# Attention of blocks 1 to 3 with one buffer of scores, the delta rule in four PSUM banks, and a copy of h in two banks for the expert dots

## The chip, the core and the metric

The kernel runs on one core of a Trainium2 chip. The metric is the time of one execution on the device in microseconds. Engines are named PE (matrix multiply), DVE (vector), ACT (scalar), POOL (GpSimd) and SP (sync). PE writes to PSUM, which has 8 banks of 512 fp32 per partition, called B[0] to B[7]. All data are fp32.

## The reference, cut to what matters

One layer over 1024 tokens of width 1024 runs a gated delta rule with 4 heads and a causal softmax attention with 8 heads of 64. Both are merged and normalised into `h`. Then each token picks 128 of 16384 experts (8 heads times 16), and each expert costs one row of two tables:

```python
def _peer(h, wq, keys, u_tab, v_tab):
    ...
    def block(args):
        h_blk, e_blk, g_blk = args
        u = jnp.take(u_tab, e_blk, axis=0)
        act = jax.nn.gelu(jnp.einsum('td,tkd->tk', h_blk, u), approximate=False) * g_blk
        vv = jnp.take(v_tab, e_blk, axis=0)
        return jnp.einsum('tk,tkd->td', act, vv)

def _layer(h, ...):
    ...
    h = _layernorm(DEEPNORM_ALPHA * h + mix @ w_o, ln1_g, ln1_b)
    h = _layernorm(DEEPNORM_ALPHA * h + _peer(h, peer_wq, peer_keys, peer_u, peer_v), ln2_g, ln2_b)
```

A row of a table is 4 KB, so 1024 x 128 x 2 rows are 1074 MB out of HBM.

## The kernel before, in words

The tokens are cut into four blocks (b = 0 to 3) of 256 and eight tiles (n = 0 to 7) of 128. A block goes through units of work: projection, delta rule (`nrm`, then for each of two tiles c `prod`, six `lev`, `wu`, `ws`, `o`, `og`), attention (16 pairs of `att` and `ato`, then `ot`), merge (`mix`, `wo`, `ln`), and the choice of experts (`top`, `cand`, `sel`, `idx`). `order()` writes them as one list `UNITS`, and each engine walks that list in program order. The projection of a block is mixed with the choice of the block before.

The expert work of earlier tiles runs beside the units. After each unit an engine does its part of `experts(s)`, and two tables, `DOTS` and `TOKS`, say how many rows of the first table (U) and of the second (V) each step takes. POOL gathers the rows: one indirect DMA brings 128 rows of 4 KB, that is 0.52 MB, into one of 18 slots of `ring` (U rows on line 775, V rows on line 789). A gather waits until its slot is free. DVE multiplies a U slot with `h` of the tile and sums (the dot, line 1205, 128 partitions by 1024). Its second operand is `h_cur` in SBUF for tiles 0 to 5 and `hp`, a copy of h in two PSUM banks, for tiles 6 and 7, whose copies ACT makes on line 831 after all other work is placed. PE weighs the V rows (line 1502), a quad of four gathers at a time, and sums them in B[6] and B[7]. ACT applies the gelu (line 836).

In blocks 1 to 3 the attention has two buffers of scores, B[0:2] and B[2:4]. A step m of it is: scores (L1708) and mask (L1711) on PE, row maximum on DVE (L1353), exponential on ACT (L1027), and beside them, for step m - 1, transposes on PE (L1719), copies on ACT (L1019) and products with the values on PE (L1731), through B[4] and B[5]. PE starts the scores of step m when the exponential of step m - 2 has read that buffer. In the delta rule, `prod` puts v transposed in B[3], k transposed in B[2] and two products in B[4] and B[5]; the levels use B[0], B[1] and B[4]; `wu` and `ws` build up in B[2], and `og` transposes through B[3]. Its products of heads are on line 1523, and its transposes on line 1518. On ACT, `kd` (L951) and `vb` (L952) are scaled from B[2] and B[3] by turns at the first level, and then `scaled` is signalled. The choice of the experts ends in `sel`, whose index is written on line 1472, and the gathers of that tile wait for it.

Of the kernel before, what the change touches and what calls it, by code (L numbers as in the profile page):

```python
# [12 lines left out]
P = 128  # L13
# [5 lines left out]
GH = 4  # L19
# [196 lines left out]
WEIGHED = [s - 1 for s in BEGUN]  # L216
SLOT, BEFORE, WIDE = slots()
# [49 lines left out]
def build(nc, x, xT, w_qkv, w_z, w_sm, w_fqk, w_fv, w_mix, w_out, w_pq, conv_w, bias96, alog96,  # L267
          norm_w, ln, eu, ev, out):
    ctx = ExitStack()
    with ctx:  # L270
# [179 lines left out]

        PN, PF = [BY] + [B[4:6]] * (NB - 1), [BY] + [B[2:4]] * (NB - 1)
        SB = [[BY[0], BY[0]]] + [[banks[:, 0:1024], banks[:, 1024:2048]]] * (NB - 1)
# [350 lines left out]
        def _(act):  # L803
# [10 lines left out]
            def experts(s):  # L814
# [7 lines left out]
                for n in range(NT):  # L822
                    if s == FETCH[n]:
                        act.wait_ge(s_h1st, 16 * (n // TT + 1))
                        act.wait_ge(s_out[n % 3], 16 * (n // 3))
                        act.dma_start(h_cur[:, n % 3, :], d_h1[n * P:(n + 1) * P, :]).then_inc(s_h[n % 3], 16)
                    if n >= NT - TT and s == max(FETCH[n], PLACED):
# [95 lines left out]
            def nrm(b, i):  # L923
                if b == 0:
                    act.wait_ge(s_const, 2)
                for k in range(4):
                    act.wait_ge(g["ssum"], 4 * b + k + 1)
                    act.activation(flat(nr[:, 2 * k:2 * k + 2, :]), B[k][:, :], ACT.Ln, bias=eps_l2[:, :])
# [14 lines left out]
            def lev(b, cl):  # L943
                c, l = divmod(cl, LEVELS)
                n = TT * b + c
                if l == 0:
# [18 lines left out]
                if l == 0:  # L965
                    for h in range(GH):
                        last = act.activation(kbg[:, h, :], B[2][:, h * P:(h + 1) * P], ACT.Copy, scale=be[:, h:h + 1])
# [6 lines left out]
            def ws(b, c):  # L974
                act.wait_ge(g["ws"], TT * b + c + 1)
                act.activation(flat(vn), B[2][:, :], ACT.Copy).then_inc(g["vn"], 1)
# [14 lines left out]
            def og_(b, c):  # L991
# [3 lines left out]
                               B[3][:, :].rearrange("p (a b) -> p a b", a=GH), ACT.Copy, scale=norm_c[:, :]  # L995
# [137 lines left out]
        def _(dve):  # L1133
# [41 lines left out]
            def experts(s):  # L1175
# [18 lines left out]
                for k in range(DOTS[s - 1], DOTS[s]):  # L1194
# [7 lines left out]
                    row = place(UPOS[k])  # L1202
                    if n >= NT - TT and c == 0:
                        dve.wait_ge(s_hp, n - (NT - TT) + 1)
                    dve.tensor_tensor_reduce(  # L1205
                        out=row, in0=row, in1=h_cur[:, n % 3, :] if n < NT - TT else hp[n % 2], scale=1.0, scalar=0.0,
# [103 lines left out]
            def lev(b, cl):  # L1310
# [3 lines left out]
                if l == 0:  # L1314
# [172 lines left out]
        def _(pe):  # L1487
# [114 lines left out]
            def nrm(b, i):  # L1602
# [11 lines left out]
                for k in range(4):  # L1614
                    pe.matmul(B[k][:, :], ones[:, :], flat(sq[:, 2 * k:2 * k + 2, :]), start=True, stop=True
                              ).then_inc(g["ssum"], 1)

            def prod(b, c):
# [5 lines left out]
                transpose4(B[3], v)  # L1624
                pe.wait_ge(g["qk"], n + 1)
                transpose4(B[2], kn)
# [4 lines left out]
                heads(B[5], kn, qn).then_inc(g["prod"], 1)  # L1631

            def lev(b, cl):
                c, l = divmod(cl, LEVELS)
                n = TT * b + c
                if l == 0:
                    pe.wait_ge(g["x0"], n + 1)
                    transpose4(B[1], X).then_inc(g["t0p"], 1)
# [12 lines left out]
                if l < LEVELS - 1:  # L1651
                    heads(B[1], X, Pm).then_inc(g["tp"], 1)
                heads(B[0], Pm, X).then_inc(g["lt"], 1)

            def wu(b, c):
# [8 lines left out]
                heads(B[2], X, vb, stop=False).then_inc(g["wu"], 1)  # L1664

            def ws(b, c):
# [3 lines left out]
                heads(B[2], wT, state, start=False).then_inc(g["ws"], 1)  # L1670
# [9 lines left out]
            def og_(b, c):  # L1680
                n = TT * b + c
                pe.wait_ge(g["og"], n + 1)
                if c + 1 < TT:
                    pe.wait_ge(g["scaled"], n + 2)
                transpose4(B[3], o).then_inc(g["ogt"], 1)

            def att(b, m):
# [7 lines left out]
                if m < MA:  # L1695
# [8 lines left out]
                    if b == 0:  # L1704
                        pe.wait_ge(s_ex[1 - r], (m + 1) // 2)
# [196 lines left out]
```

## Time and profile before

| | us |
|---|---|
| median of three runs | 3610.11 |
| lowest and highest | 3605.44, 3614.17 |
| the profiled execution | 3600.37 |
| its span in the profile | 3598.6 |
| busy: PE, DVE, ACT, POOL | 2473.3, 2109.6, 651.8, 2236.9 |

The span runs from the first instruction to the last; 1.8 us of the execution lie around it. By the page no compute engine is busy over 69% of the span. The DMA queue of the gathers (q0) takes 76.3% of the 16 DMA engines' time, and all queues together moved a mean of 359 GB/s. The stages of the blocks are found by their lines. The delta rule of block 1 runs from about 600 to 787 us and its attention to 875; block 2 has them from 1405 to 1522 and to 1687, block 3 from 2200 to 2330 and to 2534. After about 2929 us only expert work is left.

### The profile page before, as it was taken

To read this page: it belongs to the slowest core of one execution; us is meant where nothing else is said; L and a number is where in the kernel's file an instruction comes from. 1 tells how busy PE (TensorE), PEld (TensorE's weight loads), DVE (VectorE), ACT (ScalarE), POOL (GpSimd) and SP (SyncE) were. 2 spreads that over 40 slices of the span, in tenths; PEclk is the share of its full clock that TensorE was granted. 3 is DMA by queue.
4 is the path that set the end of the run, shared out by engine and by line. 5 is a ranking of instruction groups with operands and counts; after the bars stand their busy time and mean duration, and the time that the engine had idled before them with its cause. 6 is when DMAs were issued, how large, how long until landed. Compare 5 with 4: busy or idle time off the path is not lost.

```text
span 3598.6 us, 37375 instructions
## 1 busy us (share of the span) xinstructions
PE 2473.3 (69%) x12192; PEld 1529.4 (42%) x12192; DVE 2109.6 (59%) x4955; ACT 651.8 (18%) x1645; POOL 2236.9 (62%) x2093
## 2 busy tenths in 40 slices
PE   8888994677976876767977877768796730133354
PEld 6675872445744553433745543434563310000010
DVE  5133799885468776455359776464437569744400
ACT  3331321332013212321003312321101000000000
POOL 1000477777537766777666766777766667777774
PEclk9899996886988988876989988876898865566678
DMA  5223799899979999999999999999999999999998
GB/s 172 89 74 147 307 404 369 317 378 383 414 282 376 409 406 375 351 376 385 411 412 358 409 407 407 355 387 395 386 413 384 409 410 409 409 410 409 409 410 325
DMA packets 367625, 1290.16 MB, mean 359 GB/s; under 512 B 39596, under 2 KB 68148, under 8 KB 362308
## 3 DMA queue, kind: packets, MB, share of 16 engines
q0 software_dynamic: 294912, 1073.87, 76.3%
q1 hardware_dynamic: 66760, 201.33, 15.0%
q10 hardware_dynamic: 5760, 12.59, 0.9%
q8 instruction: 97, 1.59, 0.2%
q14 instruction: 96, 0.79, 0.1%
HBM read 1274.65 MB, written 12.98 MB: 358 GB/s over the span
## 4 chain that ended last, share of the span: by engine, by line
PE 25%; DMA 20%; POOL 19%; DVE 16%; issue 15%; ACT 3%; DVEq 3%; ACTq 0%; POOLq 0%; SPq 0%
DMA ring<-in_ev,idxT 13%; PE banks L1513 10%; POOL ring L789 9%; POOL ring L775 8%; DVE ring L1205 7%; DMA ring<-in_eu,eidx 4%; PE banks L1523 4%; PE banks L1502 4%; PE banks L1787 2%; DMA arena<-in_eu,eidx 1%; POOL arena L789 1%; PE banks L1564 1%; DMA wslot<-in_w_mix 1%; PE banks L1643 1%; PE banks L1708 1%
## 5 line engine op out<-in xcount | busy, mean ns | idle before, releaser
L775 POOL DMA_INDIRECT ring<-in_eu,eidx x938 | 1056.7, 1126 | 877.4 <-DVE eidx L1472 428.9
L789 POOL DMA_INDIRECT ring<-in_ev,idxT x894 | 967.3, 1082 | 361.2 <-issue 254.9
L1205 DVE CUSTOM_DVE_ANT_0 ring<-ring,h_cur 128x1024 f32<-128x1024 f32 x768 | 906.8, 1222 | 182.5 <-DMA ring<-in_eu,eidx 179.9
L1502 PE MATMUL banks<-ring,wide 128*32 128x512 f32 x3576 | 632.0, 788 | 493.9 <-DMA ring<-in_ev,idxT 417.3
L1513 PE MATMUL banks<-arena,wslot 128*128 128x256 f32 (+1 forms) x3248 | 749.6, 389 | 16.8 <-DMA wslot<-in_w_pq 9.1
L1513 PEld LDWEIGHTS banks<-arena,wslot 128*128 128x128 f32 (+1 forms) x3248 | 623.1, 194 | 173.6 <-issue 67.2
L1502 PEld LDWEIGHTS banks<-ring,wide 128*32 128x32 f32 x3576 | 120.5, 130 | 815.6 <-DMA ring<-in_ev,idxT 397.7
L1205 DVE CUSTOM_DVE_ANT_0 ring<-ring,banks 128x1024 f32<-128x1024 f32 x170 | 205.8, 1221 | 109.1 <-DMA ring<-in_eu,eidx 105.7
L1523 PE MATMUL banks<-arena 128*128 128x128 f32 x1408 | 209.2, 305 | 42.5 <-ACT arena L959 26.1
L1523 PEld LDWEIGHTS banks<-arena 128*128 128x128 f32 x1408 | 195.8, 216 | 79.3 <-ACT arena L959 33.5
L1502 PE MATMUL banks<-arena,wide 128*32 128x512 f32 x520 | 141.8, 877 | 113.5 <-DMA ring<-in_ev,idxT 62.4
L1353 DVE TENSOR_REDUCE few<-banks 128x1 f32<-128x128 f32 (+3 forms) x64 | 48.5, 757 | 220.0 <-PE banks L1711 220.0
L1513 PE MATMUL banks<-ring,wslot 128*128 128x256 f32 (+1 forms) x656 | 153.2, 391 | 11.5 <-DMA wslot<-in_w_sm 7.2
L789 POOL DMA_INDIRECT arena<-in_ev,idxT x130 | 122.6, 943 | 51.8 <-issue 46.1
L1513 PEld LDWEIGHTS banks<-ring,wslot 128*128 128x128 f32 (+1 forms) x656 | 126.7, 196 | 30.3 <-issue 12.0
L1205 DVE CUSTOM_DVE_ANT_0 arena<-arena,banks 128x1024 f32<-128x1024 f32 x86 | 104.5, 1221 | 57.2 <-DMA arena<-in_eu,eidx 55.5
L1518 PE MATMUL banks<-ident,arena 128*128 128x128 f32 x216 | 48.0, 377 | 127.1 <-DVE arena L1173 48.1
L1386 DVE TENSOR_TENSOR arena<-arena,banks 128x256 f32<-128x256 f32 x48 | 18.1, 419 | 194.7 <-PE banks L1513 194.7
L1493 PE MATMUL banks<-ident,wgt 128*128 128x128 f32 x8 | 2.8, 354 | 179.3 <-DVE wgt L1192 168.2
L1185 DVE SCALAR_TENSOR_TENSOR h_cur<-h_cur,banks 128x512 f32<-128x512 f32 x16 | 10.2, 680 | 187.8 <-PE banks L1502 187.8
L1787 PE MATMUL banks<-wslot,arena 128*128 128x512 f32 x256 | 111.7, 595 | 2.9 <-issue 2.9
L1731 PEld LDWEIGHTS banks<-arena 128*128 128x128 f32 x528 | 80.0, 236 | 60.9 <-issue 39.8
(295 smaller groups left out, 2802.2 us busy)
## 6 DMA issues: line engine op xcount, KB each, us to landing
wslot<-in_w_pq SPq DMA_DIRECT2D x64, 576.0 KB, 8.2
wslot<-in_w_mix SPq DMA_DIRECT2D x24, 1536.0 KB, 9.9
wslot<-in_w_qkv SPq DMA_DIRECT2D x48, 512.0 KB, 7.1
wslot<-in_w_fqk SPq DMA_DIRECT2D x32, 512.0 KB, 7.4
wslot<-in_w_out SPq DMA_DIRECT2D x8, 2048.0 KB, 10.4
ring<-in_eu,eidx POOLq DMA_INDIRECT x938, 14.0
ring<-in_ev,idxT POOLq DMA_INDIRECT x894
wslot<-in_w_z SPq DMA_DIRECT2D x16, 512.0 KB, 6.8
```

Of the source, the lines that this page charges most:

```text
L775: pool.indirect_dma_start(out=place(UPOS[k]), out_offset=None, in_=eu, in_offset=bass.IndirectOffsetOnAxis(ap=eidx[:, n % (2 * TT), c // T ...
L789: pool.indirect_dma_start(out=place(VPOS[k]), out_offset=None, in_=ev, in_offset=bass.IndirectOffsetOnAxis(ap=idxT[:, n % (2 * TT), t:t + ...
L1205: dve.tensor_tensor_reduce(out=row, in0=row, in1=h_cur[:, n % 3, :] if n < NT - TT else hp[n % 2], scale=1.0, scalar=0.0, op0=ALU.mult, op ...
L1353: dve.tensor_reduce(nm[:, r:r + 1], SB[b][r][:, 0:w], AX.X, ALU.max, negate=True).then_inc(s_sc[r], 1)
L1502: last = pe.matmul(BY[k][32 * j:32 * j + 32, :], wide32[:, at:at + 32], place(VPOS[4 * q + j])[:, k * 512:(k + 1) * 512], start=(m == 0), ...
L1513: last = pe.matmul(bank, w[:, k0 + k, :], rhs[:, k, :], start=(k == 0), stop=(k == nk - 1))
L1518: last = pe.transpose(bank[:, h * P:(h + 1) * P], src[:, h, :], ident[:, :])
L1523: last = pe.matmul(bank[:, h * P:(h + 1) * P], lhs[:, h, :], rhs[:, h, :], start=start and (stop or h == 0), stop=stop and (start or h == ...
L1564: last = pe.matmul(PN[b][tt][:, :], xTs[b][:, k, tt * P:(tt + 1) * P], w[:, kk, :], start=(k == 0), stop=(k == KB - 1))
L1643: pe.matmul(B[4][:, :], ident[:, :], ident[:, None, :].to_broadcast([P, GH, P]), start=True, stop=False)
L1731: last = pe.matmul(TB[b][0][:, 0:FD], pT[b][:, k, :], vh[b][:, i % 2, k, FD * j:FD * (j + 1)], start=(k == 0), stop=(k == nk - 1))
L1787: last = pe.matmul(B[4 + tt][:, :], mixT[:, k, tt * P:(tt + 1) * P], w[:, k, :], start=(k == 0), stop=(k == KB - 1))
```

## The change

In blocks 1 to 3, B[2] and B[3] hold h of the tile in turn from the end of `nrm` to `ot`. What used these banks there moves. The attention's two buffers of scores become one, B[0:2]; PE therefore waits for both semaphores of the exponentials, as it does in block 0 before. In the delta rule k transposed goes to B[5], v transposed to B[1], the second product of `prod` to B[0], `wu` and `ws` to B[0], and `og` to B[5]. The order of a few reads is changed and some waits of PE are added or put earlier, so that the shared banks are free. `kept_in_psum()` finds the runs of dots that fall in these stages. Its table is:

```python
# (tile, first dot, end, step of the copy, block)
HELD = [(0, 114, 128, 178, 1), (1, 128, 206, 180, 1), (2, 350, 384, 344, 2), (3, 384, 456, 360, 2), (4, 601, 640, 477, 3), (5, 640, 724, 496, 3)]
```

These are 14 + 78 + 34 + 72 + 39 + 84 = 321 of the 768 dots that read `h_cur` before. Each of the six runs has one copy of h on ACT, two instructions, which waits until the dots before it are done; the first dot of the run waits for the copy.

```diff
+def kept_in_psum():
+    runs = []
+    for b in range(1, NB):
+        lo, hi = DOTS[UNITS.index(("prod", b, 0))], DOTS[UNITS.index(("ot", b, 0))]
+        for n in range(lo // P, (hi - 1) // P + 1):
+            step = max(UNITS.index(("nrm", b, 0)) + 1, DOTTED[n - 1] if n else 0)
+            runs.append((n, max(lo, P * n), min(hi, P * (n + 1)), step, b))
+            assert FETCH[n] <= step
+    return runs
...
+        SS = [B[0:4]] + [[B[0], B[1], B[4], B[5]]] * (NB - 1)
+        VT, KT, KQ, UV, OG = ([B[i]] + [B[j]] * (NB - 1) for i, j in ((3, 1), (2, 5), (5, 0), (2, 0), (3, 5)))
-        SB = [[BY[0], BY[0]]] + [[banks[:, 0:1024], banks[:, 1024:2048]]] * (NB - 1)
+        SB = [[BY[0], BY[0]]] + [[banks[:, 0:1024], banks[:, 0:1024]]] * (NB - 1)
@@ ACT: experts @@
+                    for t, lo, hi, step, b in HELD:
+                        if n == t and s == step:
+                            act.wait_ge(s_dot, lo)
+                            act.wait_ge(s_h[n % 3], 16 * (n // 3 + 1))
+                            for k in range(2):
+                                last = act.activation(hp[0][:, k * 512:(k + 1) * 512], h_cur[:, n % 3, k * 512:(k + 1) * 512], ACT.Copy)
+                            last.then_inc(s_hp, 1)
@@ ACT: lev @@
-                        act.activation(kd[:, h, :], B[2][:, h * P:(h + 1) * P], ACT.Copy, scale=gd[:, h:h + 1])
-                        last = act.activation(vb[:, h, :], B[3][:, h * P:(h + 1) * P], ACT.Copy,
+                        last = act.activation(vb[:, h, :], VT[b][:, h * P:(h + 1) * P], ACT.Copy,
                                               scale=colS[:, BETA0 + h:BETA0 + h + 1])
                     last.then_inc(g["scaled"], 1)
+                    for h in range(GH):
+                        act.activation(kd[:, h, :], KT[b][:, h * P:(h + 1) * P], ACT.Copy, scale=gd[:, h:h + 1])
@@ DVE: experts @@
+                    held = [i for i, run in enumerate(HELD) if run[1] <= k < run[2]]
+                    if held and k == HELD[held[0]][1]:
+                        dve.wait_ge(s_hp, held[0] + 1)
...
-                        out=row, in0=row, in1=h_cur[:, n % 3, :] if n < NT - TT else hp[n % 2], scale=1.0, scalar=0.0,
+                        out=row, in0=row, in1=hp[0] if held else h_cur[:, n % 3, :] if n < NT - TT else hp[n % 2], scale=1.0, scalar=0.0,
@@ DVE: lev @@
                     for k in range(2):
+                        if k:
+                            dve.tensor_tensor(flat(QK), KQ[b][:, :], flat(DT), ALU.mult)
                         dve.tensor_tensor(MS[:, k, :, :], MT, levmask[:, k + 1:k + 2, :].to_broadcast([P, GH, P]),
                                           ALU.mult).then_inc(g["ms"], 1)
-                    dve.tensor_tensor(flat(QK), B[5][:, :], flat(DT), ALU.mult)
@@ PE: prod @@
+                if c and b:
+                    pe.wait_ge(g["S"], n)
+                transpose4(KT[b], kn)
@@ PE: lev, first level @@
+                    if b:
+                        pe.wait_ge(g["scaled"], n + 1)
...
+                if b and l == 0:
+                    pe.wait_ge(g["ms"], now + 2)
                 heads(B[0], Pm, X).then_inc(g["lt"], 1)
@@ PE: og @@
-                    pe.wait_ge(g["scaled"], n + 2)
-                transpose4(B[3], o).then_inc(g["ogt"], 1)
+                    pe.wait_ge(g["kbg"] if b else g["scaled"], n + 2)
+                elif b == 1:
+                    pe.wait_ge(s_ixT, TT)
+                transpose4(OG[b], o).then_inc(g["ogt"], 1)
@@ PE: att @@
                     pe.wait_ge(s_ex[r], (MA // 2) * b + m // 2)
-                    if b == 0:
-                        pe.wait_ge(s_ex[1 - r], (m + 1) // 2)
+                    pe.wait_ge(s_ex[1 - r], (MA // 2) * b + (m + 1) // 2)
@@ PE: mix @@
+                    if b:
+                        pe.wait_ge(s_dot, max(run[2] for run in HELD if run[4] == b))
```

On ACT, at the start of block 2's delta rule, the program before has these rows (L930 is the end of `nrm`, L938 to L941 are `prod`, L951 and L952 scale `kd` and `vb`):

```order
L930 ACTIVATE arena<-arena 128x2048
L938 ACTIVATE arena<-arena 128x512 [waits s_fkst1,s_fkst0,g_diff]
L939 ACTIVATE arena<-arena 128x512
L940 ACTIVATE arena<-arena 128x4
L941 ACTIVATE arena<-arena 128x4
L951 ACTIVATE arena<-banks,arena 128x128 [waits s_fvst,g_prod]
L952 ACTIVATE arena<-banks,arena 128x128
L951 ACTIVATE arena<-banks,arena 128x128
L952 ACTIVATE arena<-banks,arena 128x128
```

The changed program has these there:

```order
L954 ACTIVATE arena<-arena 128x2048
L849 ACTIVATE banks<-h_cur 128x512 [waits s_hc2,s_dot]
L849 ACTIVATE banks<-h_cur 128x512
L962 ACTIVATE arena<-arena 128x512 [waits s_fkst1,s_fkst0,g_diff]
L963 ACTIVATE arena<-arena 128x512
L964 ACTIVATE arena<-arena 128x4
L965 ACTIVATE arena<-arena 128x4
L975 ACTIVATE arena<-banks,arena 128x128 [waits s_fvst,g_prod]
L975 ACTIVATE arena<-banks,arena 128x128 x3
L979 ACTIVATE arena<-banks,arena 128x128 x4
```

The two copies of h stand ahead of `prod`'s exponentials and wait for the dots before them, and the four of `vb` stand ahead of the four of `kd`.

On PE, in block 2's attention, an odd step has these rows before (L1731 multiplies with the values of step m - 2, L1708 and L1711 are the scores of step m, L1719 the transposes of step m - 1, L1502 a quad of V rows):

```order
L1731 MATMUL banks<-arena 128x64 x5
L1708 MATMUL banks<-arena 128x512 [waits s_ex1]
L1708 MATMUL banks<-arena 128x256
L1711 MATMUL banks<-negup,ident 128x128
L1719 MATMUL banks<-ident,arena 128x128 [waits s_Oe,s_ex0]
L1719 MATMUL banks<-ident,arena 128x128 x4
L1502 MATMUL banks<-ring,wide32 32x512 [waits s_quad5]
```

The changed program has these:

```order
L1767 MATMUL banks<-arena 128x64 x5
L1744 MATMUL banks<-arena 128x512 [waits s_ex0,s_ex1]
L1744 MATMUL banks<-arena 128x256
L1747 MATMUL banks<-negup,ident 128x128
L1755 MATMUL banks<-ident,arena 128x128 [waits s_Oe,s_ex0]
L1755 MATMUL banks<-ident,arena 128x128 x4
L1531 MATMUL banks<-ring,wide32 32x512 [waits s_quad5]
```

No matmul moves against another; the first one of the scores waits for both exponential semaphores, so the wait for the step before, which stood ahead of the transposes, now stands ahead of the scores.

## Rows read from the trace of the kernel before

**Rows 1.** The page's second part: DMA busy tenths and GB/s in 40 slices.

```profile
DMA  5223799899979999999999999999999999999998
GB/s 172 89 74 147 307 404 369 317 378 383 414 282 376 409 406 375 351 376 385 411 412 358 409 407 407 355 387 395 386 413 384 409 410 409 409 410 409 409 410 325
```

**Rows 2.** Stretches: from:to, length, POOL busy (gathers), clock, DMA share, GB/s.

```profile
603.00:662.00 59.00, 39.47 (x31) 0.75 0.78 272
662.00:787.00 125.00, 98.02 (x86) 0.82 0.99 367
787.00:875.00 88.00, 70.62 (x58) 0.69 1.03 387
1405.00:1522.00 117.00, 83.57 (x76) 0.88 0.94 343
1522.00:1687.00 165.00, 127.34 (x113) 0.70 1.02 381
2200.00:2330.00 130.00, 95.10 (x84) 0.90 0.99 370
2330.00:2534.00 204.00, 160.49 (x140) 0.72 1.02 386
2960.00:3400.00 440.00, 325.59 (x349) 0.60 1.03 409
```

**Rows 3.** The gathers' lines L775 and L789: min/median/max ns.

```profile
L775 POOL DMA_INDIRECT ring<-in_eu,eidx x938: 932/937/2000, 388.4 to 3386.8; - x188
...
L789 POOL DMA_INDIRECT ring<-in_ev,idxT x894: 932/937/2072, 618.9 to 3559.6; - x179
```

**Rows 4.** The dot's line L1205: min/median/max ns by operand.

```profile
L1205 DVE CUSTOM_DVE_ANT_0 ring<-ring,h_cur x768: 1203/1221/1295, 410.9 to 2719.8; 128x1024 f32<-128x1024 f32 x192
L1205 DVE CUSTOM_DVE_ANT_0 ring<-ring,banks x170: 1215/1221/1223, 2929.2 to 3410.1; 128x1024 f32<-128x1024 f32 x170
```

**Rows 5.** Timeline, block 3's attention: gathers beside dots out of h_cur.

```profile
2389.47 0.94 POOL L789 DMA_INDIRECT ring<-in_ev,idxT  x1 [0.31 <-issue]
2390.93 1.22 DVE L1205 CUSTOM_DVE_ANT_0 ring<-ring,h_cur 128x1024 f32<-128x1024 f32 x1
2392.08 1.22 DVE L1205 CUSTOM_DVE_ANT_0 ring<-ring,h_cur 128x1024 f32<-128x1024 f32 x1
2392.12 1.99 POOL L789 DMA_INDIRECT ring<-in_ev,idxT  x1 [0.30 <-issue]
```

**Rows 6.** Timeline near 3000 us: gathers beside dots out of banks.

```profile
3001.42 0.94 POOL L775 DMA_INDIRECT ring<-in_eu,eidx  x1 [0.30 <-issue]
3001.51 1.22 DVE L1205 CUSTOM_DVE_ANT_0 arena<-arena,banks 128x1024 f32<-128x1024 f32 x1
```

**Rows 7.** Waits, 662 to 787 us: total us, times, longest (delta rule, block 1).

```profile
PE banks L1502 <- DMA ring<-in_ev,idxT: 18.6, 4, 10.4
```

**Rows 8.** Waits between 1405 and 1522 us (delta rule, block 2).

```profile
POOL ring L789 <- DVE dots L1205: 4.6, 1, 4.6
```

**Rows 9.** Waits between 1522 and 1687 us (attention, block 2).

```profile
PE banks L1502 <- DMA ring<-in_ev,idxT: 32.8, 12, 5.9
```

**Rows 10.** Waits between 2330 and 2534 us (attention, block 3).

```profile
PE banks L1502 <- DMA ring<-in_ev,idxT: 44.1, 12, 6.9
```

**Rows 11.** Timeline, block 3's attention: from an exponential to the next scores.

```profile
2388.65 1.22 DVE L1353 TENSOR_REDUCE few<-banks 128x1 f32<-128x1024 f32 x1 [8.98 <-PE banks L1711]
2390.28 1.12 ACT L1027 ACTIVATE arena<-banks,few 128x1024 f32<-128x1024 f32 x1
2394.39 1.77 PE L1708 MATMUL banks<-arena 65*128 65x512 f32 x4
```

**Rows 12.** Timeline, block 1's attention: a step with no gap.

```profile
804.05 0.69 ACT L1027 ACTIVATE arena<-banks,few 128x512 f32<-128x512 f32 x1 [0.45 <-DVE few L1353]
804.38 0.86 PE L1708 MATMUL banks<-arena 65*128 65x384 f32 x2
```

**Rows 13.** The copy of h into two banks, line L831.

```profile
L831 ACT ACTIVATE banks<-h_cur x4: 582/594/601, 2922.7 to 2947.1; 128x512 f32<-128x512 f32 x4
```

More of the change, by code:

```diff
@@ L216 @@
 WEIGHED = [s - 1 for s in BEGUN]
+def kept_in_psum():
[7 more added lines that the diff above has]
+    return runs
+HELD = kept_in_psum()
 SLOT, BEFORE, WIDE = slots()
@@ L927, in nrm @@
                     act.wait_ge(g["ssum"], 4 * b + k + 1)
-                    act.activation(flat(nr[:, 2 * k:2 * k + 2, :]), B[k][:, :], ACT.Ln, bias=eps_l2[:, :])
+                    act.activation(flat(nr[:, 2 * k:2 * k + 2, :]), SS[b][k][:, :], ACT.Ln, bias=eps_l2[:, :])
                 act.drain()
@@ L966, in lev @@
                     for h in range(GH):
-                        last = act.activation(kbg[:, h, :], B[2][:, h * P:(h + 1) * P], ACT.Copy, scale=be[:, h:h + 1])
+                        last = act.activation(kbg[:, h, :], KT[b][:, h * P:(h + 1) * P], ACT.Copy, scale=be[:, h:h + 1])
                     last.then_inc(g["kbg"], 1)
@@ L975, in ws @@
                 act.wait_ge(g["ws"], TT * b + c + 1)
-                act.activation(flat(vn), B[2][:, :], ACT.Copy).then_inc(g["vn"], 1)
+                act.activation(flat(vn), UV[b][:, :], ACT.Copy).then_inc(g["vn"], 1)
             def o_(b, c):
@@ L994, in og_ @@
                 act.activation(oTg[:, :, c * P:(c + 1) * P],
-                               B[3][:, :].rearrange("p (a b) -> p a b", a=GH), ACT.Copy, scale=norm_c[:, :]
+                               OG[b][:, :].rearrange("p (a b) -> p a b", a=GH), ACT.Copy, scale=norm_c[:, :]
                                ).then_inc(g["oT"], 1)
@@ L1202, in experts @@
                     row = place(UPOS[k])
+                    held = [i for i, run in enumerate(HELD) if run[1] <= k < run[2]]
+                    if held and k == HELD[held[0]][1]:
+                        dve.wait_ge(s_hp, held[0] + 1)
                     if n >= NT - TT and c == 0:
-                        dve.wait_ge(s_hp, n - (NT - TT) + 1)
+                        dve.wait_ge(s_hp, len(HELD) + n - (NT - TT) + 1)
                     dve.tensor_tensor_reduce(
-                        out=row, in0=row, in1=h_cur[:, n % 3, :] if n < NT - TT else hp[n % 2], scale=1.0, scalar=0.0,
+                        out=row, in0=row, in1=hp[0] if held else h_cur[:, n % 3, :] if n < NT - TT else hp[n % 2], scale=1.0, scalar=0.0,
                         op0=ALU.mult, op1=ALU.add, accum_out=dots[:, n % 2, c:c + 1]).then_inc(s_dot, 1)
@@ L1614, in nrm @@
                 for k in range(4):
-                    pe.matmul(B[k][:, :], ones[:, :], flat(sq[:, 2 * k:2 * k + 2, :]), start=True, stop=True
+                    pe.matmul(SS[b][k][:, :], ones[:, :], flat(sq[:, 2 * k:2 * k + 2, :]), start=True, stop=True
                               ).then_inc(g["ssum"], 1)
@@ L1623, in prod @@
                     pe.wait_ge(g["norm"], b + 1)
-                transpose4(B[3], v)
+                transpose4(VT[b], v)
                 pe.wait_ge(g["qk"], n + 1)
-                transpose4(B[2], kn)
+                if c and b:
+                    pe.wait_ge(g["S"], n)
+                transpose4(KT[b], kn)
                 if c:
@@ L1630, in prod @@
                 heads(B[4], kn, kbT)
-                heads(B[5], kn, qn).then_inc(g["prod"], 1)
+                heads(KQ[b], kn, qn).then_inc(g["prod"], 1)
             def lev(b, cl):
@@ L1663, in wu @@
                 heads(B[1], kbg, X)
-                heads(B[2], X, vb, stop=False).then_inc(g["wu"], 1)
+                heads(UV[b], X, vb, stop=False).then_inc(g["wu"], 1)
             def ws(b, c):
@@ L1669, in ws @@
                 pe.wait_ge(g["S"], n)
-                heads(B[2], wT, state, start=False).then_inc(g["ws"], 1)
+                heads(UV[b], wT, state, start=False).then_inc(g["ws"], 1)
             def o_(b, c):
```

## The prediction, made before the changed kernel ran

> **What bounds the kernel now.** I read the page's slices first. From about 400 us on the DMA engines are busy nine tenths or more in almost every slice, but the rate moves between 282 and 414 GB/s and stays at 409 to 410 once only expert work is left [rows 1]. So the end is set by how steadily the gathered rows come, and the question is why the rate dips.
>
> The table by stretch answers it [rows 2]. Late, with gathers almost alone, POOL issues 349 gathers in 440 us, one every 1.26 us, at 409 GB/s. In the delta rule and attention of blocks 1 to 3 it is one every 1.45 to 1.55 us in all but the first stretch, at 343 to 387 GB/s. POOL's own time per gather differs: 325.6 / 349 = 0.933 us late, but 160.5 / 140 = 1.146 us in block 3's attention. The remainder there, 204 - 160.5 = 43.5 us, is 0.31 us per gather, which is the fixed 0.30 to 0.31 us that stands before each gather also in the timeline [rows 5, 6]. POOL is therefore never waiting in that stretch; it is the bound. In block 3's attention PE waits 44.1 us for V rows, in block 2's 32.8 us [rows 9, 10], and in block 1's delta rule 18.6 us [rows 7].
>
> Why a gather takes longer: the median is 937 ns, the longest 2.0 us [rows 3]. The timeline of block 3's attention has a gather of 0.94 us with no dot beside it and one of 1.99 us that starts with a dot and is followed by a second one [rows 5]; near 3000 us, where the dot reads h out of PSUM, a gather with a dot beside it takes 0.94 us [rows 6]. The dot itself takes 1.22 us with either operand [rows 4]. So DVE reading two SBUF operands holds POOL up, and reading one of them from PSUM does not. The change gives just that to 321 dots, those of the seven stretches of rows 2 ahead of 2534 us.
>
> **The gain, step by step.** Without the hold-up each gather would take 0.937 us. The excess is then, from rows 2: 603 to 662 us 39.5 - 31 x 0.937 = 10.4; delta rule of block 1 17.4, block 2 12.4, block 3 16.4; attention of block 1 16.3, block 2 21.5, block 3 29.3. That is 123.7 us of POOL's time, an upper end if nothing else bounded.
>
> The DMA engines do. At 410 GB/s the same bytes need a share of rate / 410 of each stretch, so the room is length x (1 - rate / 410): 19.9, then 13.1, 19.1 and 12.7 (delta rules), then 4.9, 11.7 and 11.9 us (attentions), in sum 93.3 us. And the compute must be waiting for rows, or nothing moves.
>
> - Attentions: POOL's excess is above the room in all three, and in blocks 2 and 3 PE's waits are too. The room counts. But keys and values are loaded beside the gathers there, in stretches whose share already reads 1.02 to 1.03 [rows 2], so I take four fifths: 4 + 9 + 10 = 23 us (bounds 8 and 28.5).
> - Delta rule, block 1: excess 17.4, room 13.1, PE's wait 18.6 [rows 7]. I take 11 us (bounds 4 and 13).
> - Delta rule, block 2: a wait of PE for rows is none of the long ones; POOL even waits 4.6 us for a dot to free a slot [rows 8]. The compute's own chain sets this stretch. A faster POOL only fills the 18 slots further, which the attention then uses: 3 us, and the same way 4 us in block 3 (bounds 0 and 31.8, the two rooms).
> - 603 to 662 us: the next gathers wait for the choice of experts, so 0 (bounds 0 and 10.4).
>
> Sum: 23 + 11 + 3 + 4 = 41 us.
>
> **The costs.** Six copies of h, two instructions of 0.594 us each [rows 13], 1.19 us a run. The three at the start of a block stand after `nrm` on ACT and wait for dots that DVE does ahead of `prod`; ACT would next wait for DVE's difference in `prod`, which is issued behind the same dots. They lie beside DVE's work: 0. Behind the wait on ACT are only `prod`'s exponentials. The other three (tiles 1, 3 and 5) come when a tile ends and after its gelu; DVE's first dot of the new tile waits for them, and behind it the next level's mask. It holds up rows that are already there. Between 0 and 3 x 3 us; I take 2, since DVE waits for that gelu one step later anyway.
>
> One buffer of scores. PE's scores of step m now wait for the exponential of m - 1. In block 3 an exponential starts at 2390.28 and takes 1.12 us; the next scores start at 2394.39, 3.0 us after its end [rows 11]: PE was busy with transposes, values and V rows, so the wait is already over. In block 1 the steps are short: an exponential ends at 804.05 + 0.69 = 804.74 and scores start at 804.38 [rows 12]. There the new wait costs 0.4 us plus the signal. I take 2 us for block 1's 16 steps and 0 for the others (bounds 0 and 16 x 1 us; the upper end on all 48 steps is the rival below).
>
> The delta rule's waits. `scaled` needs four products on ACT after `prod`, while PE waits for three passes of DVE behind the same signal; the second mask and `QK` come on DVE behind the first mask, while PE goes through a transpose, a copy and two products with their copies; `S` is ahead of what PE waits for next; `mix` waits for dots that DVE has done ahead of `ot`, whose result PE needs anyway. Each is covered, together 1 us (bounds 0 and 5). The dot with a PSUM operand is bounded by its two rows, 1221 and 1221 ns [rows 4]: 0.
>
> Net: 41 - 5 = 36 us. The profiled execution of 3600.4 us (span and 1.8 around it) becomes 3564 us. It lies 9.7 us under the median shown, so the median of 3610.1 becomes 3574 us.
>
> **Two rules that speak against it.** The Trainium skill's page "VectorE: DVE Perf Modes", section on the TRN2 errata, gives a fixed part of 58 cycles for an SBUF source and 120 for PSUM at 0.96 GHz. By it, an estimate, each of the 321 dots would grow by 65 ns, 21 us of DVE's time, and if DVE were the bound the net would be 15 us and the median 3595 us; the trace disagrees by [rows 4].
>
> The Trainium skill's page "SBUF — State Buffer", section on the wrong bandwidth-pool intuition, puts HBM at about 358 GB/s for a core. By it the stretches at 367 to 387 GB/s would be at their ceiling and the change would give nothing, 3610 us; the 409 GB/s over 440 us [rows 2] disagrees.
>
> **The rivals.**
>
> - Full relief: all dips vanish, the compute in the delta rules included, since a level's DVE work no longer stands behind late dots. 93.3 us of room less 5: 3522 us. For it: the excess of 123.7 us exceeds the room. Against: POOL waits for slots in block 2's delta rule [rows 8], and the first stretch waits for the choice.
> - DMA is the bound in the dips too. The share reads 0.94 to 1.03 in six of seven stretches [rows 2]; if packets there are slower for their own reason, a faster POOL only queues more. Gain 5, costs 5: 3610 us. Against it: late stretches read 1.03 at 409, and POOL has no waiting time in the attention.
> - Slower: one buffer. If the exponential's end comes after PE's arrival, each step pays the maximum and the exponential, 1.22 + 1.12 = 2.34 us in block 3 [rows 11]. It decides as soon as DVE's maximum stands behind dots, so that PE, now faster because its rows are there, arrives first. With half of the 48 steps so, 24 x 2.34 = 56 us against a gain of 36: 3630 us. Against it: the 3.0 us of rows 11.
>
> **How the numbers follow.** Forecast 0.68 (its own range 3550 to 3598), full relief 0.10, DMA bound 0.13, slower 0.09. A measurement of this kernel tells about 0.2% (7 us) from no change. Faster by over that: all of full relief, nearly all of the forecast, 0.02 of the third, in sum 0.79. Within: 0.13. Slower: 0.08. The range 3536 to 3608 reaches into full relief and to the edge of the third case, and holds about 0.8.
>
> **What would show it.** Gathers in the seven stretches near 0.94 us, and POOL's busy time about 120 us less for the same 2048 gathers. The rate in block 3's attention about 400 GB/s instead of 386, PE's wait for V rows there down from 44 us to about 30, the attentions of blocks 2 and 3 some 9 and 10 us shorter, block 2's delta rule within 5 us of 117. The expert-only tail unchanged, the gain carried to the end. I am wrong if gathers stay long beside PSUM dots while the attention runs, if PE's scores wait for the exponential over 15 us in sum, or if the stages keep their lengths while POOL idles.

## The result and the profile after

The changed kernel takes 3582.9 us (median of 8 runs, 3579.5 to 3589.5) against 3608.7 us before (8 runs): a ratio of 0.9928, 95% interval 0.9917 to 0.9939, or 26 us less. The prediction said 3574, so the direction held and the gain of 36 us was 10 us too large.

The page of the changed kernel: the line of busy times, and of the 40 slices the DMA engines' busy tenths and their rate.

```profile
PE 2452.8 (68%) x12192; PEld 1515.4 (42%) x12192; DVE 2106.3 (59%) x4955; ACT 657.3 (18%) x1657; POOL 2116.2 (59%) x2093
...
DMA  4224799899979999999999999999999999999997
GB/s 171 91 71 151 300 406 370 347 382 398 396 273 377 409 403 383 358 386 401 412 410 353 409 407 396 371 376 400 411 413 379 409 409 410 410 410 409 409 410 316
```

POOL is busy 2116.2 us instead of 2236.9, 120.7 us less for the same 2093 instructions. The rate dips in the same slices as before [rows 1], and only some are shallower: the eighth slice rose from 317 to 347 GB/s and the nineteenth from 385 to 401, while the twelfth (282, now 273) and the twenty-second (358, now 353) did not. The profiled execution took 3584.9 us (span 3583.1). That of the kernel before took 3600.4, some 8 us under its median, so a comparison of these two traces alone shows 15 us of the 26.

The stretches of [rows 2], taken by the same stages of the changed kernel: length, POOL's busy time and gathers, clock, DMA share, rate.

```profile
603.00:662.00 59.00, 33.22 (x32) 0.72 0.75 268
662.00:783.00 121.00, 86.87 (x90) 0.83 1.00 393
783.00:872.00 89.00, 59.59 (x64) 0.75 1.03 392
1400.00:1515.00 115.00, 72.75 (x78) 0.87 0.96 354
1515.00:1675.00 160.00, 108.22 (x116) 0.75 1.02 391
2190.00:2320.00 130.00, 82.01 (x86) 0.89 0.99 374
2320.00:2524.00 204.00, 135.78 (x146) 0.76 1.02 390
```

A gather now takes 135.8 / 146 = 0.930 us of POOL's time in block 3's attention (it was 1.146) and 0.931 in block 1's. The rate rose from 367 to 393 GB/s in block 1's delta rule, but only from 386 to 390 in block 3's attention, and the share stands at 1.02 as before. In the seven stretches the busy time beyond 0.937 us a gather is nearly nothing: 578.4 us for 612 gathers.

The dots by operand, and a piece of the timeline in block 3's attention:

```profile
L1233 DVE CUSTOM_DVE_ANT_0 ring<-ring,banks x491: 1201/1218/1223, 615.4 to 3392.8; 128x1024 f32<-128x1024 f32 x164
L1233 DVE CUSTOM_DVE_ANT_0 ring<-ring,h_cur x447: 1204/1221/1281, 411.0 to 2702.1; 128x1024 f32<-128x1024 f32 x149
```

```profile
2388.82 0.94 POOL L792 DMA_INDIRECT ring<-in_eu,eidx  x1 [0.30 <-issue]
2389.14 1.22 DVE L1233 CUSTOM_DVE_ANT_0 ring<-ring,banks 128x1024 f32<-128x1024 f32 x1
2390.07 0.94 POOL L792 DMA_INDIRECT ring<-in_eu,eidx  x1 [0.31 <-issue]
2390.29 1.22 DVE L1233 CUSTOM_DVE_ANT_0 ring<-ring,banks 128x1024 f32<-128x1024 f32 x1
2391.31 0.94 POOL L806 DMA_INDIRECT ring<-in_ev,idxT  x1 [0.30 <-issue]
```

A dot out of `banks` has a median of 1218 ns, one out of `h_cur` 1221, as in [rows 4], now also with PE and ACT at work on the other banks. Dots follow one another without a gap, and each gather beside them takes 0.94 us, where [rows 5] had 1.99.

The trace of the kernel before says more exactly when a gather is held up. These rows stand between those of [rows 5]:

```profile
2389.79 1.22 DVE L1205 CUSTOM_DVE_ANT_0 ring<-ring,h_cur 128x1024 f32<-128x1024 f32 x1
2390.72 1.10 POOL L789 DMA_INDIRECT ring<-in_ev,idxT  x1 [0.30 <-issue]
```

The gather of 0.94 us at 2389.47 did have a dot out of `h_cur` beside it; that dot only began 0.3 us after the gather. The one of 1.10 us began 0.93 us into the dot, and the one of 1.99 us began 0.04 us into its own. Over the whole trace, gathers that start in the first 0.2 us of a dot out of `h_cur` take a mean of 1.89 us (165 of them), those that start 0.4 to 0.6 us into it 1.53 (49), and 0.8 to 1.0 us into it 1.15 (45), with or without a second dot behind it. Those that start ahead of the dot take 0.94 to 0.98. Beside dots out of `banks` the means are 0.94 us for every start. So a gather that finds such a dot under way is held until about its end, and one that is already running mostly is not.

Where POOL's time went: the waits in block 2's delta rule (1400 to 1515 us) and in block 3's attention (2320 to 2524 us), with total us, times and the longest.

```profile
POOL ring L806 <- PE banks L1531: 15.8, 5, 6.3
DVE ring L1233 <- ACT banks L849: 8.7, 1, 8.7
```

```profile
PE banks L1531 <- DMA ring<-in_ev,idxT: 52.1, 15, 7.4
...
POOL ring L792 <- PE banks L1531: 18.1, 10, 4.9
```

Before, POOL waited 4.6 us for one dot in block 2's delta rule [rows 8], 11.7 us for slots of the ring in all, and next to nothing in the attention. Now it waits 22.7 us for slots in that delta rule (28.2 in block 3's, 11.4 before), and 33.8 in block 3's attention. DVE's 8.7 us are its wait for the copy of h at the second tile. PE's wait for V rows in block 3's attention did not fall from 44.1 us [rows 10]; it is 52.1. Both waits together suggest that the rows are on their way and that the DMA engines hold them; the count of gathers in flight below bears that out.

### The profile page after: what moved, and what is told of

The parts are those of the page before. It is cut to its first block, busy times and chain, and to the rows that moved or that the text cites. A ratio compares the mean times of both kernels' runs of the same rounds, so it can differ in the third digit from the quotient of the medians.

```text
span 3583.1 us, 37437 instructions
## 1 busy us (share of the span) xinstructions
PE 2452.8 (68%) x12192; PEld 1515.4 (42%) x12192; DVE 2106.3 (59%) x4955; ACT 657.3 (18%) x1657; POOL 2116.2 (59%) x2093
## 4 chain that ended last, share of the span: by engine, by line
PE 28%; DMA 26%; DVE 18%; issue 11%; POOL 11%; DVEq 3%; ACT 3%; ACTq 0%; POOLq 0%; SPq 0%
DMA ring<-in_ev,idxT 14%; PE banks L1542 11%; DVE ring L1233 8%; DMA ring<-in_eu,eidx 8%; POOL ring L806 5%; PE banks L1531 5%; POOL ring L792 4%; PE banks L1552 4%; PE banks L1825 2%; DMA arena<-in_eu,eidx 2%; DMA arena<-in_ev,idxT 1%; PE banks L1744 1%; POOL arena L806 1%; PE banks L1676 1%; PE banks L1593 1%
## 5 line engine op out<-in xcount | busy, mean ns | idle before, releaser
L792 POOL DMA_INDIRECT ring<-in_eu,eidx x938 | 1002.9, 1069 | 944.9 <-DVE eidx L1501 433.5
L806 POOL DMA_INDIRECT ring<-in_ev,idxT x894 | 900.4, 1007 | 397.2 <-issue 237.6
L1233 DVE CUSTOM_DVE_ANT_0 ring<-ring,banks 128x1024 f32<-128x1024 f32 x491 | 582.8, 1217 | 178.7 <-DMA ring<-in_eu,eidx 153.1
L1233 DVE CUSTOM_DVE_ANT_0 ring<-ring,h_cur 128x1024 f32<-128x1024 f32 x447 | 526.8, 1221 | 116.7 <-DMA ring<-in_eu,eidx 115.5
L1552 PEld LDWEIGHTS banks<-arena 128*128 128x128 f32 x1408 | 198.4, 219 | 81.2 <-ACT arena L984 34.6
L1233 DVE CUSTOM_DVE_ANT_0 arena<-arena,banks 128x1024 f32<-128x1024 f32 x86 | 103.8, 1221 | 56.8 <-DMA arena<-in_eu,eidx 55.5
L1210 DVE SCALAR_TENSOR_TENSOR h_cur<-h_cur,banks 128x512 f32<-128x512 f32 x16 | 10.2, 682 | 192.2 <-PE banks L1531 192.2
L1531 PEld LDWEIGHTS banks<-arena,wide 128*32 128x32 f32 x520 | 24.9, 138 | 187.5 <-issue 76.8
```

What stands on the lines that cost most here:

```text
L792: pool.indirect_dma_start(out=place(UPOS[k]), out_offset=None, in_=eu, in_offset=bass.IndirectOffsetOnAxis(ap=eidx[:, n % (2 * TT), c // T ...
L806: pool.indirect_dma_start(out=place(VPOS[k]), out_offset=None, in_=ev, in_offset=bass.IndirectOffsetOnAxis(ap=idxT[:, n % (2 * TT), t:t + ...
L1233: dve.tensor_tensor_reduce(out=row, in0=row, in1=hp[0] if held else h_cur[:, n % 3, :] if n < NT - TT else hp[n % 2], scale=1.0, scalar=0. ...
L1531: last = pe.matmul(BY[k][32 * j:32 * j + 32, :], wide32[:, at:at + 32], place(VPOS[4 * q + j])[:, k * 512:(k + 1) * 512], start=(m == 0), ...
L1552: last = pe.matmul(bank[:, h * P:(h + 1) * P], lhs[:, h, :], rhs[:, h, :], start=start and (stop or h == 0), stop=stop and (start or h == ...
```

## The experiments

Each ran beside the kernel before on the same chip, and ratios are to it, with 95% intervals; the paces on the kernel before and the two kernels with the later copy were measured on another chip than the rest. The changed kernel itself ran with the first measurement alone and not beside the experiments, so a difference against it is one of two ratios, each with its own interval. The quotient of the medians differs from the ratio by up to 0.1%, 4 us; that is within the intervals.

### The dots out of SBUF again, everything else kept

```diff
-  in1=hp[0] if held else h_cur[:, n % 3, :] if n < NT - TT else hp[n % 2]
+  in1=h_cur[:, n % 3, :] if held else h_cur[:, n % 3, :] if n < NT - TT else hp[n % 2]
```

> The changed kernel with one thing undone: the 321 held dots read h_cur in SBUF again. The six copies of h, every wait, the one buffer of scores and the moved banks stay. Theory A (the whole gain is the relief of POOL, and the bank plan costs a few us): POOL busy back from 2116 to about 2237 us, gathers beside these dots up to 2.0 us again, time 3609 to 3617 us, that is 0 to 8 us above the kernel before. Rival B (one buffer and the waits cost a lot, and the relief is worth more than the 26 us seen): 3624 us or more. Rival C (the gain comes from the moved banks and reordered reads): stays near 3583 us.

Measured: 0.9987 (0.9975 to 0.9999), 3607.8 us. The two attentions (blocks 2 and 3) in this kernel and then in the changed one:

```profile
1535.00:1694.00 159.00, 122.55 (x110) 0.77 1.03 389
2350.00:2557.00 207.00, 162.30 (x140) 0.74 1.01 378
```

```profile
1522.00:1675.00 153.00, 102.79 (x110) 0.75 1.02 391
2328.00:2523.00 195.00, 131.14 (x140) 0.76 1.02 389
```

A gather is back at 162.3 / 140 = 1.159 us, and block 3's attention, with 140 gathers issued in it in both kernels, takes 207 us instead of 195. So the relief is 0.9928 - 0.9987 = -0.59%, 21 us (about 15 to 27), and the rest of the change costs nothing: it came out 5 us (0 to 9) under the kernel before. POOL is busy 2242.6 us again. Theory A holds but for the sign of its small cost, which was expected at 0 to 8 us above. Rivals B and C fall.

The 12 us of block 3 lean on which traces are compared, though. The kernel before has this row for the same stage:

```profile
2339.00:2534.00 195.00, 153.63 (x133) 0.73 1.02 386
```

It takes 195 us too, but with 7 gathers fewer issued in it. From its first to its last scores the stage took 196 us there, 203 us in the kernel with one buffer alone, and 207 us both here and in the kernel before with fewer loads, all four with long gathers; 135, 137, 139 and 139 gathers landed in it, one every 1.45 to 1.49 us. Where the attention's gathers are relieved (the changed kernel, the attention alone, the later copy) it took 197 us in all three traces, for 136 to 138 gathers landed, one every 1.43 to 1.45 us. So the stage is shorter in part because rows come somewhat faster, and in part because fewer of them fall into it. In block 2 the same two groups took 159 to 164 and 154 to 156 us, in block 1 87 to 88 and 84 to 88.

### The relief in one stage only

```diff
+  stage = [b_ for b_ in range(1, NB) if DOTS[UNITS.index(("att", b_, 0))] <= k < DOTS[UNITS.index(("ot", b_, 0))]]
-  in1=hp[0] if held else h_cur[:, n % 3, :] if n < NT - TT else hp[n % 2]
+  in1=hp[0] if held and not stage else h_cur[:, n % 3, :] if n < NT - TT else hp[n % 2]
```

The second kernel has `held and stage`.

> The changed kernel, but only the held dots ahead of the attention (delta rule) read h from PSUM; those in the attention read h_cur. Theory A1 (POOL's freed time is worth the same in both stages, by its size: 57 of 124 us lie in the delta rules): POOL busy about 2180 us, 3595 to 3600 us. Rival A2 (the attention was bound by the DMA engines anyway, so its relief is worth nothing and the delta rules hold all the gain): 3583 to 3588 us. Rival A3 (the delta rules are bound by their own chain, the attention holds the gain): 3603 to 3609 us.

> The opposite: only the held dots in the attention read h from PSUM. A1: 3590 to 3597 us, POOL busy about 2175 us. A2: 3604 to 3609 us. A3: 3583 to 3588 us. If the two gains of this run and of the delta-only run add up to more than 26 us, rows gathered ahead in one stage replace relief in the other; if to less, both are needed together.

Measured: the delta rules alone 0.9979 (0.9966 to 0.9992), 3605.4 us; the attention alone 0.9940 (0.9919 to 0.9962), 3593.4 us. Against the kernel with no relief (0.9987) these are 3 and 17 us, in sum 20 of 21; by the medians of these runs, 2 and 14 us. The intervals allow some 6 and 9 us either way, so that the two neither replace nor need each other is likely but not shown. Block 3's attention with the relief in the delta rules alone, and with it in the attention alone:

```profile
2330.00:2531.00 201.00, 157.67 (x135) 0.72 1.00 374
```

```profile
2339.00:2534.00 195.00, 132.15 (x141) 0.74 1.03 394
```

374 against 394 GB/s. The attentions hold most of the gain, about four fifths by the ratios. The truth lies between A1 and A3: the time of the delta rules alone is in A3's range, that of the attention alone in A1's. 57 of the 124 us of POOL's time lay in the delta rules and brought 3 to 4 us. A2 falls. The delta rule's interval against the kernel with no relief would not tell its 3 us from nothing; that the changed kernel lies 4 us under the attention alone points the same way, within the intervals too.

### One buffer of scores alone, on the kernel before

```diff
-  SB = [[BY[0], BY[0]]] + [[banks[:, 0:1024], banks[:, 1024:2048]]] * (NB - 1)
+  SB = [[BY[0], BY[0]]] + [[banks[:, 0:1024], banks[:, 0:1024]]] * (NB - 1)
-  if b == 0:
-      pe.wait_ge(s_ex[1 - r], (m + 1) // 2)
+  pe.wait_ge(s_ex[1 - r], (MA // 2) * b + (m + 1) // 2)
```

> The kernel before with only the one buffer of scores in blocks 1 to 3 (and its wait of PE for the exponential of the step before), nothing else. My step said 2 us for block 1 and 0 for the others: 3609 to 3613 us. The rival of the prediction (maximum and exponential stand open on many steps) says 3625 us or more; it would show as time of PE waiting for the exponential ahead of the scores.

Measured: 1.0004 (0.9986 to 1.0021). The second buffer was worth nothing that these runs can tell (6 us either way). In the changed kernel PE's whole wait for an exponential ahead of scores is this row:

```profile
PE banks L1744 <- ACT arena L1052: 0.8, 2, 0.4
```

0.8 us over 48 steps, two times 0.4, where the rival of the prediction priced 56.

### Fewer loads of keys and values in the attention

```diff
-  W, par, row = T * (b + 1), i % 2, FOX0 + 2 * i
+  W, par, row = 8 if b and i >= 2 else T * (b + 1), i % 2, FOX0 + 2 * i
...
-  W, par = T * (b + 1), i % 2
+  W, par = P if b and i >= 2 else T * (b + 1), i % 2
```

Both kernels of this pair leave part of the attention's work out: two of the four pairs of heads are computed from incomplete keys and values, so their times count and their results do not.

> The changed kernel with less other DMA in the attention of blocks 1 to 3: for the third and fourth pair of heads the keys are loaded 8 columns wide and the values 128 rows long (the scores and products of these heads are then computed from stale data; this part of the computation is changed). It takes about 4.7 MB and 4600 packets of 512 bytes away, by their busy times some 15 us of the 16 DMA engines. Theory D (with the hold-up gone the DMA engines bound the attention, which is why it runs at 390 GB/s with a share of 1.02 and 7 to 9 gathers in flight): 3583 becomes 3565 to 3573 us, most of it in the attentions. Rival E (the 18 slots and the landing time bound it, or PE's chain): 3578 to 3584 us.

> The same cut of loads in the kernel before (the same part of the computation is changed). Theory D has POOL's issue as the bound of its attentions, with 3 to 5 gathers in flight, so taking other DMA work away gives less than in the changed kernel: 3602 to 3609 us. If DMA engines were the bound there too (the prediction's rival of no change), it gives the same 10 to 18 us: 3592 to 3600 us.

Measured: the changed kernel 0.9858 (0.9835 to 0.9881), 3561.2 us; the kernel before 1.0004 (0.9986 to 1.0022), 3610.8 us. The attentions of blocks 2 and 3 in the one and in the other:

```profile
1517.00:1666.00 149.00, 105.30 (x112) 0.74 1.02 399
2314.00:2500.00 186.00, 131.55 (x140) 0.76 1.02 397
```

```profile
1526.00:1689.00 163.00, 127.86 (x111) 0.70 0.99 371
2346.00:2552.00 206.00, 163.03 (x138) 0.72 0.99 367
```

This is the clearest of the experiments. Taking other DMA work away does nothing while the gathers are held up (a gather 1.15 and 1.18 us, rate down to 371 and 367, share 0.99), and gives 25 us (the difference of the ratios, 0.70%; about 16 to 34) once they are not. Theory D holds and rival E falls. The kernel before was bound by POOL's issue in the attention, and the changed one by the DMA engines. Counting gathers issued less gathers landed (their 4096-byte packets, 128 a gather, sampled each microsecond) gives 2.4 and 2.8 in flight in the last two stretches, 3.1 and 4.6 in the kernel before, 7.1 and 7.9 in the changed one. The DMA share does not tell these apart: in block 3's attention it is 1.02 before and after. The loads taken away were fewer than expected: by the traces 4.3 MB and some 3800 packets, and the queue of these loads is busy 12 us less over the 16 engines in the changed kernel (14 in the kernel before). The packets of the gathers took 5 us less too, in the changed kernel alone. The two traces differ by 23 us, 20 of them in the attentions. The gain of 25 us is above these 17 us, but its interval begins at 16; whether there is a rest to explain is open.

### The pace of the rows

```diff
-  "prod": 12.0, "lev": 5.0, ... "att": 2.5, "ato": 1.5,
+  "prod": 12.0, "lev": 6.0, ... "att": 2.0, "ato": 1.2,
```

The further step has lev 7.0 and prod 14.0. The third kernel has the first step's paces on the kernel before.

> The changed kernel with other paces of the expert rows: the weights that spread them over the units go from 5.0 to 6.0 for lev, from 2.5 and 1.5 to 2.0 and 1.2 for att and ato. Rows asked for in the attentions of blocks 1 to 3 fall from 70, 127, 165 to 59, 110, 136, those of the delta rules of blocks 2 and 3 rise from 87, 82 to 97, 97, and the rest goes to the merge and the choice. Theory F (the delta rules of blocks 2 and 3 leave the DMA engines at 354 and 374 GB/s because they ask for too few rows, while POOL waits for slots 23 to 28 us in each): filling them gives 5 to 18 us, 3565 to 3578 us, with over 380 GB/s there. Rival G (the delta rule's own chain is lengthened by each dot and each quad put into it): 3583 to 3600 us.

> As e7_pace but further: lev 7.0, prod 14.0, att 2.0, ato 1.2; 110 rows in the delta rules of blocks 2 and 3, 104 and 131 in their attentions, 58 in block 1's. Theory F: no more than the run before it gains, 3565 to 3580 us, since 110 rows times 1.28 us are 141 us, the length of these delta rules. Rival G: 3590 to 3615 us.

> The kernel before, dots out of h_cur and two buffers of scores, with only the paces of the run e7_pace (lev 6.0, att 2.0, ato 1.2). Theory H (the pace moves rows out of the attentions, and since POOL's issue bounded these, fewer rows there take the bound away by another road): it gains about as much as in the changed kernel, 3585 to 3595 us, and then relief and pace overlap little or much according to the distance to 3561. If the pace only pays once POOL is relieved: 3603 to 3612 us.

Measured: 0.9855 (0.9832 to 0.9879), 3561.0 us; the further step 0.9865 (0.9844 to 0.9885), 3563.8 us; on the kernel before 0.9932 (0.9912 to 0.9951), 3581.4 us. In order, blocks 2 and 3 of the first of these, delta rule and attention of each:

```profile
1374.00:1521.00 147.00, 97.81 (x103) 0.86 1.00 383
1521.00:1659.00 138.00, 92.55 (x99) 0.71 1.03 394
2181.00:2331.00 150.00, 109.15 (x110) 0.89 1.03 402
2331.00:2502.00 171.00, 110.47 (x118) 0.76 1.03 391
```

The same two delta rules of the changed kernel:

```profile
1380.00:1522.00 142.00, 87.28 (x92) 0.86 0.97 360
2186.00:2328.00 142.00, 89.34 (x92) 0.86 0.99 376
```

They ran at 360 and 376 GB/s and now run at 383 and 402, and take 147 and 150 us instead of 142 for 11 and 18 gathers more. The attentions take 138 and 171 us instead of 153 and 195. Theory F holds, with a gain over the changed kernel of 0.73%, 26 us (about 17 to 36), above the 5 to 18 expected; the further step gives no more, as expected. Rival G's time (3583 us or more) falls. What it named is there, but small: the delta rules became 5 and 8 us longer, 0.4 to 0.5 us for each gather more, while the attentions became 15 and 24 us shorter for 11 and 22 gathers less, 1.1 to 1.4 us for each. A row costs less in the delta rule, where the DMA engines were not the bound. Fewer dots are held in PSUM with these paces, 305 instead of 321.

Block 3's attention with these paces on the kernel before:

```profile
2347.00:2516.00 169.00, 131.21 (x116) 0.78 1.03 391
```

The pace alone gives 25 us, and the change on top of it another 28 us (0.77%, some 11 us either way), against 26 us without it. No overlap can be seen, which theory H left open.

### The wait for the second copy

```diff
-  runs.append((n, max(lo, P * n), min(hi, P * (n + 1)), step, b))
+  runs.append((n, lo if P * n < lo else DOTS[step + 3], min(hi, P * (n + 1)), step, b))
-  act.wait_ge(s_dot, lo)
+  act.wait_ge(s_dot, lo if n % TT == 0 else P * n)
```

> The changed kernel, but in blocks 2 and 3 the second tile's dots read h_cur for the first six dots (384 to 389, 640 to 645) and PSUM only from then on, so DVE no longer stands still for the copy behind the gelu (8.7 and 12.4 us of waits in the changed kernel's trace). My step said the stall costs 2 us, since DVE waits for the gelu one step later anyway: 3578 to 3584 us. If the stall is on the path: 3563 to 3573 us.

> Paces of e7_pace and the later use of the second copy together. If the stall costs nothing: 3558 to 3563 us, as e7_pace. If it is on the path where the delta rule takes more dots: 3550 to 3556 us.

Measured: 0.9937 (0.9923 to 0.9952), 3586.8 us, and with the paces 0.9875 (0.9859 to 0.9892), 3562.1 us. Neither is faster than its partner (0.9928 and 0.9855). DVE's waits for the copy, 8.7 and 12.4 us in blocks 2 and 3, are gone from the trace of the first of these kernels, and its time did not fall: they are off the path, as far as some 6 us can be told.

## Why the prediction came out as it did

- **The mechanism** was right. A gather that starts in a dot with two SBUF operands takes up to 2.0 us, in one with a PSUM operand 0.94, in the attention as in the tail, and 120.7 us of POOL's time went, 123.7 by the sum. With the operand back in SBUF and all else kept, the long gathers and 21 us came back. The reading of [rows 5] was not exact: the short gather there had a dot beside it that began later, and it is not a second dot that makes a gather long.
- **Attentions, 23 us predicted, 17 measured.** That the room and not POOL's excess would count was right. The term that was too large is the room itself. I measured it against 410 GB/s, the rate of gathers alone, and took a fifth off. The rate with keys and values beside is 389 to 394 GB/s at a share of 1.02 to 1.03. With that ceiling instead, the trace before (381 and 386 GB/s) has a room of 165 x (1 - 381 / 391) + 204 x (1 - 386 / 390) = 6 us, and the run with the dots out of SBUF (389 and 378 GB/s) 159 x (1 - 389 / 391) + 207 x (1 - 378 / 390) = 7 us. That is too little by as much as the prediction was too large. The formula takes the bytes of a stage as fixed, and they are not: 207 us at 378 GB/s are 78 MB, 195 us at 389 GB/s are 76. Which sum would have given 17 us is open. By the lengths of the stages block 1's attention, for which 4 us were taken, gained nothing that the traces can tell.
- **Delta rules, 18 us predicted (11 + 3 + 4), 3 to 4 measured.** This is the step that failed by most. In block 1 I took PE's wait of 18.6 us [rows 7] for time that the stage would lose. It fell to 9.0 us in the trace of the changed kernel, but from `nrm` to the first scores the stage went only from 184.5 to 181.1 us, and PE's wait for rows in the attention behind it grew from 10.7 to 16.7 us. Delta rule of the changed kernel, then the attention before and after:

```profile
PE banks L1531 <- DMA ring<-in_ev,idxT: 9.0, 4, 5.7
PE banks L1502 <- DMA ring<-in_ev,idxT: 10.7, 2, 9.2
PE banks L1531 <- DMA ring<-in_ev,idxT: 16.7, 4, 8.0
```

Over both stages PE's wait fell by 3.6 us (29.3 to 25.7) and the time by 3 us (272.5 to 269.5). One engine's wait inside one stage is an upper end, not the gain: most of it moved to the next stage. And part of what POOL gained was waited off against the choice of the experts, 16.6 us where it was 10.2:

```profile
POOL ring L792 <- DVE eidx L1501: 16.6, 1, 16.6
```

- In blocks 2 and 3 the small terms were right in kind: the stage's length did not follow POOL, and its waits for slots grew. What I missed is what the pace showed: these stages ask for too few rows, and that is a matter of the table, not of POOL.
- **Costs, 5 us predicted, none measured.** The copies and the stall at the second tile: 2 us were taken, and the runs with the later copy show no gain from taking the stall away. One buffer of scores: 2 us taken, 0.8 us in the trace, and a ratio of 1.0004 by itself. The delta rule's waits: 1 us taken, nothing seen. The whole plan without relief came out 5 us faster than the kernel before, with an interval that begins at 0.4 us; no run tells which part does that, or whether it is more than noise.
- **In sum:** -17 - 4 - 5 = -26 us against -23 - 18 + 5 = -36.
- **The rivals.** Full relief fell: the dips of the delta rules stayed (354 and 374 GB/s). That the DMA engines bound everything was wrong for the kernel before, and is right for the attention of the changed one. The slower case fell by its own row, 0.8 us for 56.
- **The two rules that spoke against it.** The 58 and 120 cycles of the Trainium skill's page "VectorE: DVE Perf Modes" (section on the TRN2 errata) would by the prediction's estimate have made the PSUM dots 65 ns longer; their median is 3 ns shorter. The 358 GB/s of the Trainium skill's page "SBUF — State Buffer" (section on the wrong bandwidth-pool intuition) was passed before the change by the 381 to 409 GB/s of [rows 2], and the stretches at 389 to 402 GB/s that the change or the pace brought about show that those were no ceiling either.
- **The signs I named.** Gathers near 0.94 us: yes. About 120 us less POOL: yes. Block 2's delta rule within 5 us of 117: yes, 115. 400 GB/s in block 3's attention: no, 390. PE's wait there down to 30 us: no, 52. Block 2's attention 9 us shorter: 158 to 153 us by trace, 159 to 153 against the run without relief. Block 3's 10 us shorter: not against the trace before (both 195, with 133 and 140 gathers issued), but 207 to 195 against the run without relief. The tail unchanged: yes, 507 us after tile 6's last dot against 505. Of the signs of being wrong, one came true in part: the delta rules of blocks 2 and 3 kept their lengths (117 to 115 us and 130 to 130 by the stretches) while POOL waited 22.7 and 28.2 us for slots there.

## What to carry to other kernels

When DVE reads two large SBUF operands beside gathers that POOL issues, look at the duration of the gather by what DVE does at the moment when the gather starts; in this kernel, a free pair of PSUM banks for the operand that stays removed the hold-up at no cost to the dot. Price such a relief against the rate that the stage reaches with its own other transfers beside it, and test what bounds it by taking transfers away. Then look at the table that hands out the work: here moving rows from the stage that was bound by DMA to ones that ran below the rate the engines reach gave 26 us, no less than the relief (21 us), and the two together give the best complete kernel of the study, 3561 us, a ratio of 0.9855 to the one before, some 50 us. Do not tell a starved stage from a saturated one by the DMA share alone: it read 1.02 in both, and the gathers in flight told them apart.

## What was not expected of the hardware

- Whether a gather is held up depends on which of the two starts first: 1.89 us on average when it starts in the first 0.2 us of a dot with two SBUF operands, 0.94 to 0.98 when it starts ahead of one.
- Taking about 12 us of the DMA engines' time in small and strided loads away gave 25 us (0.70%, about 16 to 34) in the kernel that they bound. No run here tells whether the difference is real, or why.
- One execution differs from the next by as much as this change is worth in a stage: block 3's attention took 195 us in the trace of the kernel before (span 3598.6) with 133 gathers issued, and 206 us with 138 in that of the same kernel with fewer loads (span 3610.6), and the medians of the two are equal (3610 and 3611 us). A gain of ten microseconds in one stage has to be read from several traces.
